# A hybrid attention and mLSTM block on 8 cores: the prefix steps reordered, and twelve extra matmuls in each of them

## The chip, the cores and the metric

The program runs on the 8 cores of one Trainium2 chip, four on each die. Every core runs the same program on its own data, with no exchange between cores. The metric is the device time of the slowest core in microseconds (us); lower is better.

## What is computed

One transformer layer over x of shape 4 x 8192 x 1024 in float32. Cut to what matters:

```python
h = rmsnorm(x, norm_pre_mix)
aq, ak, av, mq, mk, mv, mo, mi, mf, gates = split(h @ w_in)       # 1024 -> 4360
attn_out = sliding_window_attention(rope(aq), rope(ak), av, sinks) # window 128
mq, mk = split(silu(causal_depthwise_conv(concat(mq, mk), conv_w, conv_b)))  # width 4
cell = mlstm_chunkwise(mq, mk, mv, mi + b_i, mf + b_f)             # chunks of 128, state carried
#   per chunk: b = cumsum(log_sigmoid(f)); m_loc = max(g - b + i)
#   C_new = exp(g + m - m_new) * C + exp(m_loc - m_new) * (kw^T v); the same for n; m_new = max(g + m, m_loc)
mlstm_out = sigmoid(mo) * head_rmsnorm(cell)
merged = g_attn * (attn_out @ w_ab) + g_mlstm * (mlstm_out @ w_mb)
x = x + rmsnorm(merged @ w_out, norm_post_mix)
h2 = rmsnorm(x, norm_pre_ffn)
gate, up = split(h2 @ w_ffn_in)                                    # 1024 -> 2 x 2816
x = x + rmsnorm((silu(gate) * up) @ w_ffn_out, norm_post_ffn)
```

## The kernel before, in words

Each core produces one half (4096 rows) of one of the four sequences. The mLSTM state runs through the whole sequence, so every core first runs over a *prefix* of 4096 rows for the state alone (the other half of the sequence, or zeros for a core with the first half), then over its own 4096 rows in full, and last over the same rows with the feed-forward part. So the program has three stretches: **prefix**, **main**, **FFN**.

Prefix and main go in tiles t of 256 rows, each made of two chunks g = 2t and 2t + 1 of 128 rows. The prefix has NP = 16 tiles. A loop `for s in range(-2, NP)` is software-pipelined: in step s TensorE (PE) projects tile t = s + 2 and updates the state with tile s. The same loop, with the same variables s, t and b (tile s exists), stands once in each engine's program (`pe_mix`, `act_mix`, `dve_mix`, `pool_mix`, and `sp_mix` for the DMA queue), and the order of the calls in it is written out by hand. Each engine works strictly in that order, and the engines meet only in semaphores: a producer counts `full` or a named semaphore up, a consumer waits for a count. PSUM has eight banks; six are a ring that each unit of PE's work takes in turn (`take`), and it waits until the bank's last reader has freed it. Banks 6 and 7 are not used in the prefix.

The work of one prefix step, with the names that are used below:

- SyncE's queue brings x rows into one of three buffers `xb` (`load_x(g)`, which waits for `head(g - 3)`), and float32 weights into four staging buffers (`load_later(j)`, which waits for an earlier cast).
- `square_x` (ScalarE, ACT) sums the squares of a chunk of x, `rstd_x` (GpSimd, POOL) makes the inverse root, `head` (VectorE, DVE) scales x to `h_sb` in bf16. This is made for the next tile (nx = t + 1).
- `turn_h(g)` (PE) transposes `h_sb` of a chunk, eight 128x128 blocks; `evict_h` (ACT) copies the result to `hT`.
- `proj_kvg` (PE) makes the gates' 8 columns, `kvg` (DVE) adds the bias. `log_f` (ACT: Exp, then Ln, which needs a table load) makes log f; `cumsum` (PE) sums it; `alpha` (DVE) writes `ab`; `turn_ab` (PE) transposes it; `running_max` (DVE, eight small dependent instructions) carries the maximum m from chunk to chunk; `decay` (ACT), `to_spread` (DVE) and `spread` (PE) bring it to all partitions; `log_w` (DVE) and `exp_w` (ACT) make the weights of the keys.
- `proj_mqk(t, m)` (PE, eight matmuls of 260 columns) projects 128 of the q and k columns; in the prefix only m = 2 and 3 (k). `conv(t, m)` (DVE) is the convolution of width 4, four dependent instructions; `tanh_c` (ACT, needs the tanh table) and `silu` (DVE) finish it.
- `turn_mk(g)` (PE) transposes k, `proj_tok("MV", g)` (PE, eight matmuls of 512 columns) projects v, `evict_kt` and `evict_mv` (ACT) copy them out, `weigh_v(g)` (POOL) weights v, `state_in(g)` (PE) multiplies, and `state(g)` (DVE) adds to the state.
- `cast(j)` (POOL) scales and rounds a staged piece of weights, two pieces a step.

The first tile that the main stretch needs (t = 16) is projected in step s = 14 with q and more of k as well, and s = 15 projects nothing. The main loop begins with `scores`, line L420.

All matmuls of the projections are recorded at one line, L287, since a helper issues them; they are told apart by their operands and shapes: 128x8 is `proj_kvg`, 128x260 is `proj_mqk`, 128x512 is a token projection. L300 is `turn_h`, L345 is `turn_ab`, L351 and L352 are `spread`.

## Time and profile before

| | |
|---|---|
| median of 3 runs | 2550.74 us (2573.3, 2550.74, 2398.19) |
| profiled execution, its own time | 2396.26 us |
| its span, slowest core | 2394.4 us (cores 2388.7 to 2394.4) |
| PE busy | 2078.5 us, 87% |
| DVE, ACT, POOL busy | 988.9, 840.8, 948.1 us |
| mean granted clock of PE, by core | 0.932 to 0.942 of full speed |

The span runs from the first to the last instruction, and the profiled execution's own time is 1.9 us more. Busy shares are of the whole span: the three stretches have different limits, so a stretch has to be read by itself. The prefix ends near 384 us, when the main loop's first `scores` start, and the FFN begins near 1400 us.

### The profile page before, as it was taken

What the parts mean: (1) busy time and instruction counts of PE and PEld (TensorE: products, weight loads), DVE (VectorE), ACT (ScalarE), POOL (GpSimd) and SP (SyncE); (2) the same over time, 40 slices, a digit from 0 to 9 for tenths busy, and PEclk for the clock granted to TensorE, in tenths of its full rate; (3) what the DMA queues carried; (4) which work ended last, traced back from release to release, by engine and by line L of the source; (5) the groups of instructions that cost most, each with busy time, mean ns of one, the idle gap of its engine ahead of it and who ended that gap; (6) DMA issues with size and microseconds to landing.
All of it is one profiled execution on the core that took longest, in us unless ns stands there. A gap on an engine that the chain in (4) does not pass through costs nothing. (4 is left out here: it accounts for less than half of the span.)

```text
span 2394.4 us, 44921 instructions; the slowest of 8 cores (2388.7 to 2394.4 us)
## 1 busy us (share of the span) xinstructions
PE 2078.5 (87%) x13801; PEld 1189.9 (50%) x13801; DVE 988.9 (41%) x2455; ACT 840.8 (35%) x1907; POOL 948.1 (40%) x1342
## 2 busy tenths in 40 slices
PE   2666664799999999999999839699999999999998
PEld 1333342566666666666666614244444444444443
DVE  3554454666666666666665312121222121212121
ACT  2554433444444444444444322122222222212111
POOL 3555546766555565655556432110111111110102
PEclk7777777899999999999999969799999999999999
DMA  6333333111111111111011179730202021211101
GB/s 177 106 110 123 112 91 99 38 56 56 56 56 56 56 56 56 55 52 50 30 38 46 45 155 153 114 97 18 88 19 88 28 79 36 71 45 62 44 27 53
DMA packets 77543, 167.50 MB, mean 70 GB/s; under 512 B 8192, under 2 KB 36352, under 8 KB 77184
## 3 DMA queue, kind: packets, MB, share of 16 engines
q1 hardware_dynamic: 51440, 147.32, 19.6%
q0 software_dynamic: 25872, 17.30, 5.6%
q8 instruction: 120, 1.97, 0.3%
q14 instruction: 111, 0.91, 0.1%
HBM read 148.35 MB, written 33.55 MB: 76 GB/s over the span
## 5 line engine op out<-in xcount | busy, mean ns | idle before, releaser
L1762 PE MATMUL PS<-f_h2T,f_Wfi 128*128 128x512 bf16 x2816 | 617.0, 380 | 4.0 <-DMA f_Wfi<-w_fi 2.6
L1762 PEld LDWEIGHTS PS<-f_h2T,f_Wfi 128*128 128x128 bf16 x2816 | 274.8, 98 | 332.5 <-issue 9.6
L287 PE MATMUL PS<-hT,Wi 128*128 128x256 bf16 (+1 forms) x2816 | 351.1, 278 | 0.6 <-DVE Wi L979 0.5
L1805 PE MATMUL PS<-f_Wfo,f_actT 128*128 128x512 bf16 x1408 | 311.4, 383 | 18.7 <-DMA f_Wfo<-w_fo 18.7
L287 PE MATMUL PS<-Wi,hT 128*128 128x512 bf16 (+2 forms) x1800 | 316.0, 321 | 2.2 <-ACT hT L740 1.0
L1876 DVE TENSOR_TENSOR f_actT<-f_sg,PS 128x512 bf16<-128x512 bf16 x176 | 120.6, 686 | 456.1 <-PE PS L1762 412.2
L287 PEld LDWEIGHTS PS<-hT,Wi 128*128 128x128 bf16 x2816 | 276.5, 100 | 58.3 <-issue 7.2
L1805 PEld LDWEIGHTS PS<-f_Wfo,f_actT 128*128 128x128 bf16 x1408 | 138.2, 98 | 190.6 <-issue 27.4
L1839 ACT ACTIVATE f_sg<-PS 128x512 bf16<-128x512 f32 x176 | 104.3, 596 | 363.8 <-PE PS L1762 362.3
L287 PEld LDWEIGHTS PS<-Wi,hT 128*128 128x128 bf16 x1800 | 141.5, 101 | 132.0 <-issue 41.9
L1887 DVE SCALAR_TENSOR_TENSOR f_r<-PS,f_yst,f_gains 128x512 f32<-128x512 f32 x64 | 45.1, 746 | 308.5 <-POOL f_yst L1727 308.5
L1719 POOL TENSOR_SCALAR f_hst<-f_hst 128x1 f32<-128x1 f32 x32 | 6.7, 210 | 379.2 <-ACT f_junk L1817 379.2
L1073 DVE SCALAR_TENSOR_TENSOR cacc<-PS,convw_s,cacc 128x256 f32<-128x256 f32 x288 | 139.2, 483 | 32.8 <-DVE cacc L1073 1.8
L1725 POOL TENSOR_TENSOR f_yst<-f_yst 128x1 f32<-128x1 f32 x32 | 6.2, 192 | 367.0 <-ACT f_junk L1854 367.0
L300 PE MATMUL PS<-idb_s,h_sb 128*128 128x128 bf16 x512 | 50.9, 259 | 111.5 <-DVE h_sb L984 108.9
L1449 POOL TENSOR_TENSOR mergedT<-prb 128x256 bf16<-128x256 f32 x128 | 92.9, 726 | 129.1 <-DVE prb L1172 127.0
L1854 ACT ACTIVATE f_junk<-PS 128x512 bf16<-128x512 f32 x64 | 38.2, 597 | 300.2 <-PE PS L1805 300.2
L773 ACT ACTIVATE tg<-PS 128x512 bf16<-128x512 f32 x128 | 76.2, 595 | 175.8 <-PE PS L287 174.9
L287 PE MATMUL PS<-Wo,mergedT 128*128 128x512 bf16 x512 | 119.0, 387 | 14.1 <-DVE rsq L1186 9.2
L1375 POOL TENSOR_TENSOR Vp<-mvb,ew 128x516 bf16<-128x516 bf16 x64 | 69.6, 1087 | 148.7 <-ACT mvb L746 136.9
L1172 DVE SCALAR_TENSOR_TENSOR prb<-tg,PS 128x512 f32<-128x512 bf16 x128 | 87.4, 682 | 90.6 <-PE PS L287 88.9
L300 PEld LDWEIGHTS PS<-idb_s,h_sb 128*128 128x128 bf16 x512 | 39.7, 116 | 124.9 <-issue 120.4
(168 smaller groups left out, 3014.1 us busy)
## 6 DMA issues: line engine op xcount, KB each, us to landing
xb<-xp SPq DMA_DIRECT2D x32, 512.0 KB, 4.2
xb<-xm SPq DMA_DIRECT2D x32, 512.0 KB, 4.0
xr<-xm SPq DMA_DIRECT2D x32, 512.0 KB, 4.8
out<-xr SPq DMA_DIRECT2D x32, 512.0 KB, 2.8
f_xh<-out SPq DMA_DIRECT2D x32, 512.0 KB, 6.5
f_xr<-out SPq DMA_DIRECT2D x32, 512.0 KB, 4.3
out<-f_xr SPq DMA_DIRECT2D x32, 512.0 KB, 2.7
f_Wfi<-w_fi POOLq DMA_DIRECT2D x22, 512.0 KB, 27.4
```

What stands on the lines that cost most here:

```text
L287: ins = e.matmul(out_ap, lhsT=l, rhs=r, start=(i == 0), stop=(i == n - 1))
L300: ins = e.transpose(B[:, k * 128:(k + 1) * 128], h_sb[g % 2][:, k * 128:(k + 1) * 128], idb[:])
L773: e.activation(out=tg[i % 2][:], in_=P[:, 0:2 * T1], func=AF.Tanh, scale=0.5).then_inc(f, 1)
L1073: ins = STT(out=y, in0=P[:, 1 + j:1 + j + T1], scalar=convw[:, m, j:j + 1], in1=y, op0=ALU.mult, op1=ALU.add)
L1172: STT(out=pr[i % 2], in0=tg[i % 2][:], scalar=1.0, in1=P[:, :], op0=ALU.add, op1=ALU.mult).then_inc(f, 1)
L1375: TT(out=Vp[g % 2][:, :, 0:129], in0=mvb[g % 2][:, :, 0:129], in1=bc(ew[t % 2][:, 0, c * 4:c * 4 + 4], 2, 129), op=ALU.mult).then_inc(vp_d ...
L1449: TT(out=mergedT[:, ob, :], in0=pr[i % 2][:, 0:T1], in1=pr[i % 2][:, T1:2 * T1], op=ALU.add).then_inc(mg_done, 1)
L1762: ins = e.matmul(RING[u % NR], lhsT=l, rhs=r, start=(i == 0), stop=(i == n - 1))
L1805: ins = e.matmul(RING[u % NR], lhsT=actT[:, jb, c * 128:(c + 1) * 128], rhs=Wfo[:, jb, nh * 512:(nh + 1) * 512], start=(jb == 0), stop=(jb ...
L1839: e.activation(out=sg[jb % 2][:], in_=RING[u % NR], func=AF.Silu).then_inc(rfree[u % NR], 1)
L1876: e.tensor_tensor(out=actT[:, jb, :], in0=sg[jb % 2][:], in1=RING[u % NR], op=ALU.mult).then_inc(rfree[u % NR], 1)
L1887: e.scalar_tensor_tensor(out=r2[nh], in0=RING[u % NR], scalar=yst[:, g % 8, 3:4], in1=gains2[:, 1, nh * 512:(nh + 1) * 512], op0=ALU.mult, ...
```

## The change

Nothing of the computation changes. The prefix loop is written in another order on all five queues, and PE gets matmuls whose result nobody reads:

- `warm(n)` issues n matmuls of 128x512 into bank 6, with no wait: `warm(8)` ahead of `proj_kvg` and `warm(4)` ahead of `turn_ab`, in steps s > 0.
- `cumsum(t)` and `turn_ab(t)` move from the next step into the step that projects tile t, behind `spread`; `alpha(t)` and `running_max(t)` move with them on DVE, `log_f(t)` moves to the front of ACT's step, and `ab` gets two buffers.
- On DVE, `conv(t, 3)` moves directly behind `conv(t, 2)`, the first `head` ahead of the convolutions and the second behind the first `silu`.
- `state_in` and `state` of a step's second chunk move to the start of the next step.
- `square_x` writes its unused elementwise result to `aoT` instead of `h_sb`, so it no longer waits for `turn_h`; `head` has that wait now.
- POOL's `weigh_v` moves behind the first `cast` and, for the second chunk, behind the second `rstd_x`.
- The weight pieces are loaded four pieces ahead of their cast instead of in the same step, and the weight loads stand behind and between the loads of x.

```diff
-            ab = sb("ab", [128, 2, 8], F32)
+            ab = [sb("ab%d" % i, [128, 2, 8], F32) for i in range(2)]
...
+                def warm(n):
+                    for i in range(n):
+                        e.matmul(PS[6][:, :], lhsT=onesb[:], rhs=Wi[:, i % 8, C_MV:C_MV + 512], start=True, stop=True)
...
                     if a:
                         turn_h(2 * t)
+                    if b:
+                        turn_mk(2 * s)
+                    if a:
                         turn_h(2 * t + 1)
-                    if 0 <= s + 1:
-                        cumsum(s + 1)
-                    if b:
-                        turn_mk(2 * s)
+                    if s > 0:
+                        state_in(2 * s - 1)
+                    if b:
                         turn_mk(2 * s + 1)
-                        proj_tok("MV", 2 * s, C_MV)
-                    if 0 <= s + 1:
-                        turn_ab(s + 1)
+                    if s > 0:
+                        warm(8)
...
+                    if a:
+                        cumsum(t)
+                    if b:
+                        proj_tok("MV", 2 * s + 1, C_MV)
+                        state_in(2 * s)
+                    if s > 0:
+                        warm(4)
+                    if a:
+                        turn_ab(t)
...
                 def square_x(g):
                     e.wait_ge(x_in[g % 3], 16 * (g // 3 + 1))
-                    if g >= 2:
+                    if g >= 4:
+                        e.wait_ge(x_rs, g - 3)
+                    if g < 2 * NP + 4:
+                        junk = aoT[g % 2][:].rearrange("p a b -> p (a b)")
+                        if g >= 2:
+                            e.wait_ge(x_ssq, g - 1)
+                    else:
+                        junk = h_sb[g % 2][:]
                         b, u = at["hT", g - 2]
                         e.wait_ge(full[b], u + 1)
...
                 def head(g):
                     e.wait_ge(x_rs, g + 1)
+                    if 2 <= g < 2 * NP + 4:
+                        b, u = at["hT", g - 2]
+                        e.wait_ge(full[b], u + 1)
...
+                for j in range(NSTG):
+                    load_later(j)
                 for s in range(-2, NP):
-                    for j in range(*load_at[s]):
-                        load_later(j)
+                    j0, j1 = load_at[s]
                     if 2 * s + 9 <= 2 * NP + 1:
                         load_x(2 * s + 9)
+                    if j0 < j1:
+                        load_later(j0 + NSTG)
                     if 2 * s + 10 <= 2 * NP + 1:
                         load_x(2 * s + 10)
+                    for j in range(j0 + 1, j1):
+                        load_later(j + NSTG)
```

On PE, one prefix step in the middle stands before as follows, from the step's two `turn_h` (L300) on; L338 is `cumsum`, L358 is `turn_mk`, L368 is `state_in`:

```order
L300 MATMUL PS<-idb_s,h_sb 128x128 x16
L338 MATMUL PS<-lfp,trif_s 128x8
L358 MATMUL PS<-idb_s,mqkT 128x128 x4
L287 MATMUL PS<-Wi,hT 128x512 x8
L345 MATMUL PS<-idf_s,ab 4x128 x4
L287 MATMUL PS<-Wi,hT 128x8 x16
L287 MATMUL PS<-Wi,hT 128x512 x8
L368 MATMUL PS<-Vp,ktm 64x129 x4
L287 MATMUL PS<-hT,Wi 128x260 x8
L351 MATMUL PS<-Rm,onesf_s 128x8
L352 MATMUL PS<-Rm,sel_s 128x12
L287 MATMUL PS<-hT,Wi 128x260 x8
```

The gates' transposition L345 stood ahead of the projections of its step. After the change the first part of the same step on PE is this; L472 is `warm`:

```order
L300 MATMUL PS<-idb_s,h_sb 128x128 x8
L358 MATMUL PS<-idb_s,mqkT 128x128 x2
L300 MATMUL PS<-idb_s,h_sb 128x128 x8
L368 MATMUL PS<-Vp,ktm 64x129 x4
L358 MATMUL PS<-idb_s,mqkT 128x128 x2
L472 MATMUL PS<-Wi,onesb_s 128x512 x8
L287 MATMUL PS<-Wi,hT 128x8 x16
L287 MATMUL PS<-hT,Wi 128x260 x8
L287 MATMUL PS<-Wi,hT 128x512 x8
L287 MATMUL PS<-hT,Wi 128x260 x8
```

and the second part this:

```order
L351 MATMUL PS<-Rm,onesf_s 128x8
L352 MATMUL PS<-Rm,sel_s 128x12
L338 MATMUL PS<-lfp,trif_s 128x8
L287 MATMUL PS<-Wi,hT 128x512 x8
L368 MATMUL PS<-Vp,ktm 64x129 x4
L472 MATMUL PS<-Wi,onesb_s 128x512 x4
L345 MATMUL PS<-idf_s,ab 4x128 x4
```

The projections of k now follow the transposes with only the warm matmuls and the gates between, and `cumsum` and `turn_ab` close the step. On DVE, the same step before, from the three dependent instructions of `conv(t, 2)` on (L1073; L1062 is `log_w`, L1081 `silu`, L1094 `state`, L984 `head`, L1030 `alpha`):

```order
L1073 SCALAR_TENSOR_TENSOR cacc<-PS,convw_s,cacc 128x256 x3
L1062 TENSOR_TENSOR d<-ab,PS 128x16
L1063 COPY fs<-PS 128x12
L1081 SCALAR_TENSOR_TENSOR mqkT<-ctanh,cacc 128x256
L1071 TENSOR_SCALAR cacc<-PS,convw_s,convb_s 128x256
L1073 SCALAR_TENSOR_TENSOR cacc<-PS,convw_s,cacc 128x256 x3
L1094 SCALAR_TENSOR_TENSOR Cst<-Cst,fs,PS 128x129 x2
L984 TENSOR_SCALAR h_sb<-xb,xrs 128x1024
L1081 SCALAR_TENSOR_TENSOR mqkT<-ctanh,cacc 128x256
L1030 TENSOR_TENSOR ab<-PS,gb 128x8
```

and after (L1008 is `head`, L1105 `silu`, L1118 `state`, L1054 `alpha`, L1061 the first of `running_max`):

```order
L1008 TENSOR_SCALAR h_sb<-xb,xrs 128x1024
L1095 TENSOR_SCALAR cacc<-PS,convw_s,convb_s 128x256
L1097 SCALAR_TENSOR_TENSOR cacc<-PS,convw_s,cacc 128x256 x3
L1095 TENSOR_SCALAR cacc<-PS,convw_s,convb_s 128x256
L1097 SCALAR_TENSOR_TENSOR cacc<-PS,convw_s,cacc 128x256 x3
L1086 TENSOR_TENSOR d<-ab,PS 128x16
L1087 COPY fs<-PS 128x12
L1054 TENSOR_TENSOR ab<-PS,gb 128x8
L1055 COPY ab<-PS 128x8
L1105 SCALAR_TENSOR_TENSOR mqkT<-ctanh,cacc 128x256
L1008 TENSOR_SCALAR h_sb<-xb,xrs 128x1024
L1118 SCALAR_TENSOR_TENSOR Cst<-Cst,fs,PS 128x129 x2
```

Both convolutions now follow each other, with no `silu` between them, and the second `head` follows the first `silu`.

## Rows read from the trace of the kernel before

**Rows 1.** Stretches: us, busy PE, PEld, DVE, ACT, POOL, clock, DMA share, GB/s

```profile
60.90:337.00 276.10, 179.58 (x1269) 103.67 (x1269) 141.15 (x467) 134.30 (x254) 147.43 (x159) 0.76 0.38 115
440.00:800.00 360.00, 336.74 (x2907) 234.04 (x2908) 227.02 (x606) 172.54 (x447) 213.83 (x324) 0.98 0.17 53
```

**Rows 2.** Single prefix steps, from second `turn_h` to second `turn_h`, same columns

```profile
80.47:99.92 19.45, 12.56 (x91) 7.10 (x91) 9.68 (x34) 9.53 (x19) 11.53 (x15) 0.76 0.36 108
...
215.74:234.59 18.85, 11.55 (x91) 6.88 (x92) 10.09 (x34) 9.54 (x19) 10.43 (x11) 0.86 0.36 113
...
312.64:337.06 24.42, 15.93 (x100) 9.40 (x100) 11.65 (x38) 9.85 (x20) 10.09 (x10) 0.71 0.44 134
```

**Rows 3.** Waits, 0 to 440 us: total, times, longest

```profile
PE PS L300 <- DVE h_sb L984: 108.9, 19, 17.7
DVE hp L1037 <- PE PS L345: 75.1, 17, 5.1
```

**Rows 4.** PE in order of time: start, us, instructions, idle before and releaser

```profile
215.74 1.01 PE L300 MATMUL PS<-idb_s,h_sb 128*128 128x128 bf16 x8 [4.63 <-DVE h_sb L984]
...
217.60 2.95 PE L287 MATMUL PS<-Wi,hT 128*128 128x512 bf16 x8
220.48 1.04 PE L345 MATMUL PS<-idf_s,ab 128*4 128x128 f32 x8
221.45 2.30 PE L287 MATMUL PS<-Wi,hT 128*128 128x8 bf16 x24
...
223.92 1.07 PE L287 MATMUL PS<-hT,Wi 128*128 128x260 bf16 x8
226.60 0.36 PE L351 MATMUL PS<-Rm,onesf_s 128*128 128x8 f32 x2 [1.61 <-DVE Rm L1056]
...
234.59 1.01 PE L300 MATMUL PS<-idb_s,h_sb 128*128 128x128 bf16 x8 [5.17 <-DVE h_sb L984]
```

**Rows 5.** DVE in the same step, in order of time

```profile
221.63 0.41 DVE L1037 TENSOR_REDUCE hp<-PS 4x2 f32<-4x256 f32 x1 [3.91 <-PE PS L345]
...
224.82 0.90 DVE L984 TENSOR_SCALAR h_sb<-xb,xrs 128x1024 bf16<-128x1024 f32 x1
...
227.01 1.66 DVE L1073 SCALAR_TENSOR_TENSOR cacc<-PS,convw_s,cacc 128x256 f32<-128x256 f32 x3
...
230.62 0.43 DVE L1081 SCALAR_TENSOR_TENSOR mqkT<-ctanh,cacc 128x256 bf16<-128x256 bf16 x1 [1.80 <-ACT ctanh L780]
...
233.70 0.74 DVE L984 TENSOR_SCALAR h_sb<-xb,xrs 128x1024 bf16<-128x1024 f32 x1
```

**Rows 6.** Half microseconds of that step, columns of Rows 1

```profile
224.50:225.00 0.50, 0.49 (x5) 0.19 (x2) 0.46 (x3) 0.50 (x3) 0.50 (x1) 1.00 0.00 0
...
232.50:233.00 0.50, 0.00 (x0) 0.00 (x0) 0.40 (x2) 0.00 (x0) 0.00 (x0) 1.00 0.00 0
...
233.50:234.00 0.50, 0.00 (x0) 0.00 (x0) 0.50 (x3) 0.43 (x2) 0.00 (x0) 0.50 0.00 0
```

**Rows 7.** The chain that ended last, pieces by start: a piece of the FFN

```profile
1597.77 17.27 PE PS L1762 x80
```

**Rows 8.** ACT in order of time: `evict_h` twice, `square_x`, `tanh_c`'s table load

```profile
216.57 1.92 ACT L740 ACTIVATE hT<-PS 128x1024 bf16<-128x1024 bf16 x2
...
221.20 1.05 ACT L732 ACTIVATE h_sb<-xb 128x1024 bf16<-128x1024 f32 x1
...
228.80 1.28 ACT L780 ACT_TABLE_LOAD   x1 [3.18 <-DVE cacc L1073]
```

**Rows 9.** POOL in order of time: `rstd_x`'s root, the step's two casts

```profile
223.05 0.57 POOL L1361 TENSOR_TENSOR xrs<-xrs,nhalf 128x1 f32<-128x1 f32 x1
223.60 3.54 POOL L1348 TENSOR_SCALAR Wi<-mergedT,gpre_s 128x512 bf16<-128x512 f32 x2
...
229.29 3.19 POOL L1348 TENSOR_SCALAR Wi<-prb,gpre_s 128x512 bf16<-128x512 f32 x2
```

**Rows 10.** The stretch with the most DMA traffic, columns of Rows 1

```profile
20.00:40.00 20.00, 5.13 (x40) 3.58 (x40) 10.54 (x28) 4.31 (x9) 0.74 (x3) 0.71 0.93 265
```

**Rows 11.** PE where the prefix ends: `cumsum` of step 15, `scores` of step 16

```profile
371.68 0.57 PE L338 MATMUL PS<-lfp,trif_s 128*128 128x8 f32 x2 [9.93 <-ACT lfp L789]
...
383.82 1.04 PE L420 MATMUL PS<-kT,qT 64*128 64x256 bf16 x8
```

More of the change, by code:

```diff
@@ L492, in pe_mix @@
                         proj_tok("q", 2 * t, C_AQ)
-                    if b:
-                        proj_tok("MV", 2 * s + 1, C_MV)
-                        state_in(2 * s)
-                    if t == NP - 1 or main:
-                        turn_qk(2 * t + 1 if t == NP - 1 else 2 * t)
-                    if main:
+                        turn_qk(2 * t)
                         proj_mqk(t, 0)
@@ L503, in pe_mix @@
                         proj_mqk(t, 2)
+                    if b:
+                        proj_tok("MV", 2 * s, C_MV)
+                    if a:
+                        proj_mqk(t, 3)
                     if 0 <= s + 1:
@@ L696, in sp_mix @@
                     if s == NP:
-                        for j in range(*load_at[s]):
+                        for j in range(load_at[s][0] + NSTG, NL):
                             load_later(j)
@@ L848, in act_mix @@
                         evict_h(2 * t)
[L849 removed]
                     if b:
                         evict_kt(2 * s)
[L852 removed]
+                    if a:
+                        evict_h(2 * t + 1)
+                    if nx:
+                        square_x(2 * nx)
+                    if s + 1 >= 0:
+                        decay(s + 1)
+                    if b:
+                        evict_kt(2 * s + 1)
+                    if a:
+                        log_f(t)
+                    if main:
+                        evict_qk(2 * t)
+                        tanh_c(t, 0)
+                        tanh_c(t, 1)
+                    if b:
                         evict_mv(2 * s)
                     if nx:
[L855 removed]
+                        square_x(2 * nx + 1)
+                    if a:
+                        tanh_c(t, 2)
                     if b:
                         evict_mv(2 * s + 1)
[L858 to L870 removed]
                     if s + 1 >= 0:
@@ L874, in act_mix @@
                         tanh_c(t, 3)
-                    if main:
+                    if t == NP - 1 or main:
                         evict_qk(2 * t + 1)
-                    if a:
-                        log_f(t)
                 for s in range(NP, NT + 2):
@@ L1207, in dve_mix @@
                     nx = s + 3 if s + 3 <= NP else (NP + 1 if s == NP - 1 else None)
+                    if s > 0:
+                        state(2 * s - 1)
                     if s + 1 >= 0:
-                        alpha(s + 1)
-                        running_max(s + 1)
+                        to_spread(s + 1)
                     if a:
@@ L1213, in dve_mix @@
                         kvg(2 * t + 1)
+                    if nx:
+                        head(2 * nx)
                     if main:
                         rope_q(2 * t)
-                    if nx:
-                        head(2 * nx)
-                    if b:
-                        state(2 * s)
-                    if s + 1 >= 0:
-                        to_spread(s + 1)
-                    if main:
                         conv(t, 0)
@@ L1230, in dve_mix @@
                         silu(t, 1)
+                    if a and not main:
+                        conv(t, 3)
                     if s + 1 >= 0:
@@ L1233, in dve_mix @@
                     if a:
+                        alpha(t)
                         silu(t, 2)
+                    if main:
                         conv(t, 3)
-                    if b:
-                        state(2 * s + 1)
                     if nx:
                         head(2 * nx + 1)
+                    if b:
+                        state(2 * s)
                     if a:
                         silu(t, 3)
+                        running_max(t)
+                    if s == NP - 1:
+                        state(2 * s + 1)
                 for s in range(NP, NT + 2):
@@ L1484, in pool_mix @@
                     j0, j1 = load_at[s]
-                    if b:
-                        weigh_v(2 * s)
                     if nx:
@@ L1490, in pool_mix @@
                         cast(j0)
+                    if main:
+                        add_k(2 * t)
+                        add_k(2 * t + 1)
+                        add_q(2 * t)
+                        add_q(2 * t + 1)
+                    if b:
+                        weigh_v(2 * s)
+                    if nx:
+                        rstd_x(2 * nx + 1)
+                    if b:
+                        weigh_v(2 * s + 1)
                     if a:
                         keep(t + 1)
-                    if b:
-                        weigh_v(2 * s + 1)
-                    if main:
-                        add_k(2 * t)
-                    if t == NP - 1 or main:
-                        add_k(2 * t + 1)
-                    if main:
-                        add_q(2 * t)
-                    if nx:
-                        rstd_x(2 * nx + 1)
-                    if main:
-                        add_q(2 * t + 1)
+                    if t == NP - 1:
+                        add_k(2 * t + 1)
                     for j in range(j0 + 1, j1):
```

33 lines of the change are left out of this document (8 added, 25 removed).

## The prediction, as it was made before the result

> **What bounds the kernel now.** I read the stretches first. The prefix takes 276 us from its third tile to its last, with PE busy 180 us of it at a mean granted clock of 0.76; the main stretch has PE busy 94% at 0.98 [rows 1]. The change touches the prefix alone, and the FFN and the main loop from its second step on keep their code. So the question is one number, the length of a prefix step, times 13: the second `turn_h` of tile 3 starts at 80.47 and that of tile 16 at 337.06, 256.6 us for 13 steps, 19.7 us each; a plain one takes 18.9 to 19.6, the last one, which also makes k of the attention, 24.4 [rows 2].
>
> No engine fills a step. In the one of 18.85 us PE is busy 11.6, DVE 10.1, ACT 9.5, POOL 10.4 [rows 2]. It is a loop through all of them, which the waits name: PE waits 108.9 us in all for `head`, DVE 75.1 us for `turn_ab` [rows 3]. In order of time: the second `turn_h` starts at 215.74, and behind it stand a `proj_tok` of 2.95 us and `turn_ab`, done at 221.5 [rows 4]; DVE sat idle 3.91 us for it and starts `running_max` at 221.63; in its fixed order follow `kvg`, the first `head` (224.82), the first convolution (226.4 to 228.7), 1.80 us of waiting for `tanh_c`, whose table load comes only when the convolution is done [rows 5, 8], the second convolution, and only then the second `head` at 233.70 [rows 5]. PE had nothing to do from 229.5 on, waits 5.17 us and starts the next `turn_h` at 234.59 [rows 4]. In that wait the granted clock falls: still 1.00 at 232.5, 0.50 at 233.5, that is 1.2 in place of 2.4 GHz [rows 6]. The next projection then runs partly at the lower level (2.95 us for eight matmuls, where eight at full clock take 1.73 [rows 4, 7]).
>
> **The change: what leaves the loop.** `running_max` and with it `turn_ab` no longer stand between `turn_h` and the convolutions, since they now end the step before; the convolutions follow each other, so the table load and `tanh` (1.28 + 0.42) run beside the second; `state` is out of the way. The loop from the end of one second `turn_h` (H) to the next is now, by durations of the trace: `state_in`, `turn_mk` and `warm(8)` 1.9 (in their shade `evict_h`, half of 1.92 [rows 8]), gates 0.4, `proj_mqk` 0.9 and 0.17 of its tail: H + 3.4. DVE's first `head` must go first; it waits for `evict_h`, `square_x` (1.15 with its accumulator's read) [rows 8] and `rstd_x` (0.9 with its two hand-overs, 0.57 of it the root [rows 9]) and ends at H + 4.2. Two convolutions of 2.3 each (1.66 for the last three instructions [rows 5]) end at H + 8.7, `log_w` and `alpha` at 9.2, `silu` 9.5, second `head` 10.2 (0.74 [rows 5]), `turn_h` 10.9.
>
> **PE's own work.** At full clock a 512-column matmul costs 17.27/80 = 0.216 us [rows 7]. Eight make 1.73; the gates 2.30 - 1.73 - 0.17 = 0.4; eight of 260 columns 0.9; `turn_ab` 1.0; `spread` 0.4 [rows 4]; a `turn_h` a quarter of 1.73, 0.45; `cumsum`, `turn_mk` and both `state_in` 0.9 together, an estimate from their spacing. The step: 0.9 + 0.4 + 1.8 + 3.5 + 1.0 + 0.4 + 0.9 = 8.9 us, and twelve warm matmuls 2.6 more: **11.5 us**. So PE's own row of work is longer than the loop of 10.9: PE becomes the bound, and most of the warm matmuls lie on its path, not in a wait. Of `warm(8)` about 0.7 us covers the wait for `evict_h`; `warm(4)` covers the wait for `alpha`, due at H + 9.2 as PE gets there at 9.3. Without them the step would be near 10.9. What they buy is that no wait of PE is long: the clock stays at 1.00, as in the main stretch, where PE is as dense on all eight cores [rows 1].
>
> **DVE and POOL.** DVE's busy 10.1 [rows 2] and some 0.8 between its dependent instructions make 10.9. POOL has 10.4 [rows 2] with casts of 3.54 and 3.19 [rows 9]; in its new order it starts `rstd_x` at H + 2.4, casts until 7.0, `weigh_v` and `rstd_x` until 9.0, waits for `evict_mv` until 9.3, and its second cast ends at 13.8 to 14.1, when the next step's `rstd_x` is due at 11.5 + 2.4 = 13.9. That is a third engine at its end. Bounds of a step are thus 11.5 below and, if the three add a wait to each other each time, about 13.5 above; I take **12.2**, nearer the lower, since each cross-wait worked out is 0 to 0.3 us.
>
> When POOL casts beside it, `head` takes 0.90, without it 0.74 [rows 5, 9], and POOL will now be busy 86% of a step. The Trainium skill (GPSIMD Engine Reference, section 1, Specifications) says that GpSimd shares its SBUF interfaces with VectorE, with contention for DVE's two-port modes and for two SBUF inputs. The trace agrees (0.90 against 0.74); were all of DVE's 10.9 us so stretched (a fifth), its step would be 13.1 and the time 2289.
>
> **DMA.** A step moves 1 MB of x and 1 MB of weights: at 12.2 us 172 GB/s, against 108 now [rows 2] and 265 reached once [rows 10]. Each x load has a whole step of slack, each weight load two. I cost it at nothing. If that cover is gone, it is 2.1 MB / 265 GB/s = 7.9 us, still below the step.
>
> **The ends.** Before tile 3 the two early steps gain from the shorter loop, but POOL's first cast waits for its DMA as before, and `warm` is absent: I take 9 us off 80.5 (bounds 2 and 12). From the second `turn_h` of tile 16 to `scores` it is 383.82 - 337.06 = 46.8 us now [rows 2, 11], with 9.93 us of PE waiting for `log_f`, which stood behind all four convolutions [rows 11]. After: q and k of the attention, six projections, `turn_qk` behind POOL's `add_q`, near 21 us; then step 15 with DVE's `running_max` at its start and one `weigh_v` at its end, near 12: 33 us, so 14 less (bounds 5 and 17). Main step 16 waits for POOL's casts as before, and I take nothing for it.
>
> **The sum.** 9 + 14 + 256.6 - (12 x 12.2 + 13.7 for the step with k of the attention) = 9 + 14 + 256.6 - 160.1 = 119.5 us. From the profiled execution's 2396.26 that gives **2277 us**. The median of the runs shown, 2550.74, lies 154 us higher, but the lowest, 2398.19, is within 0.1% of the profiled one, and it is this level that I forecast. The measurement tells 2% (48 us) from no change.
>
> **The rivals.** (a) *DVE and POOL drag the loop*: each waits for the other in every step, 13.5 to 14 us. For it: both stand within 0.6 us of the period. Against: the waits worked out are short. It costs 13 x 1.5 = 20 more: 2297.
>
> (b) *The clock stays below full* although PE is dense, because now all eight cores are. At 0.86, the best mean of a prefix step now [rows 2], PE's 11.5 become 13.4: 13 x 1.2 = 16 more, 2293; at 0.76 [rows 1] 15.1 and 2315. Against it stands 0.98 over 360 us of the main stretch [rows 1]. The Trainium skill (TensorE: Matmul & The Clock Gate, Part 1) says that dense matmuls on three cores of a die take the die to 1.95 GHz; by that the step would be 14.2 and the time 2303. This trace does not agree in its main stretch: 0.98.
>
> (c) *Slower than before.* The warm matmuls sit on PE's path, and if PE ran at 1.2 GHz throughout, its 11.5 us would be near 22, 2.3 more than a step's 19.7 now: 30 us in 13 steps and some 5 at the ends, 2431. It decides from a mean clock of 11.5/19.7 = 0.58; before, with a third of each step idle, it is 0.76.
>
> (d) *The change doesn't take effect*: another wait holds the step where it is, such as the DMA queue's order (a weight load that waits for a cast stands ahead of the x loads). The step then stays between 16 and 19: 2330 to 2370. Against: the waits in that queue are counts reached a step ahead.
>
> **Chances.** Forecast (11.5 to 13 us a step, 2264 to 2288) 0.60; (a) 0.20; (b) 0.10; (c) 0.03; (d) 0.07. The range takes the forecast's and (a)'s cases and the nearer half of (b), with the bounds of the ends: 2262 to 2308. Faster by over 2% (below 2348) are all but (c) and half of (d): 0.93; within 2% 0.05; slower by more, the worse part of (c), 0.02.
>
> **What would show it.** In the changed profile: prefix steps of 12.2 us with PE busy over 90% at a clock of 1.00; PE's wait for `head` gone from 108.9 to a few us; DVE's for `turn_ab` likewise; POOL busy near 86% of a step; `scores` at about 264 us. A step near 11 would mean that I overpriced the warm matmuls; a step over 13 with PE waiting for `head` that DVE or POOL bounds; one over 13 with PE busy and the clock below 1 is (b).

## The result, and the profile after

The changed kernel takes 2287.75 us (median of 2286.66, 2287.59, 2287.91 and 2291.15). The kernel before took 2398 us on the same chip. The ratio is 0.954, with a 95% interval of 0.952 to 0.956: 4.6% faster. Two of the three runs of before shown ahead (2573.3 and 2550.74) were disturbed ones, which the comparison leaves out. The forecast was 2277, range 2262 to 2308.

The profiled execution took 2286.66 us (span 2285.1), 109.6 less than before's 2396.26. The starts of the second `turn_h` of tiles 3 and 16 and of `scores` divide it: 80.47, 337.06 and 383.82 before, 73.84, 238.17 and 274.48 after. So the start gives 6.6 us, the 13 steps 256.6 - 164.3 = 92.3, the end 46.8 - 36.3 = 10.5. What follows `scores` takes 2010.6 us in both. The 6.6 us of the start are the least certain of the three: the kernels without and with twice the warm matmuls (below) do the same up to this point, and their profiles have it at 70.14 and 71.40.

Stretches and single steps after, with the columns of [rows 1]:

```profile
74.00:230.00 156.00, 148.12 (x1267) 90.75 (x1290) 130.48 (x419) 118.79 (x225) 134.83 (x141) 1.00 0.61 167
...
172.79:185.39 12.60, 11.68 (x101) 7.17 (x103) 10.47 (x34) 9.55 (x18) 10.89 (x12) 1.00 0.58 169
222.86:238.17 15.31, 12.98 (x111) 8.14 (x112) 13.29 (x43) 9.67 (x19) 11.73 (x11) 1.00 0.25 70
```

Twelve steps from 73.84 to 222.86 take 149.0 us, 12.4 each; PE is busy 95% of that stretch, at a granted clock of 1.00 where it was 0.76 [rows 1]; the last step takes 15.3. The waits of PE, 0 to 440 us, against [rows 3]:

```profile
PE PS L300 <- DVE h_sb L1008: 22.4, 3, 18.3
PE PS L345 <- DVE ab L1055: 14.2, 15, 4.2
```

The wait for `head` fell from 108.9 us in 19 places to 22.4 in 3, of which 18.3 is the one at the start. In its place stands a short wait of `turn_ab` for `alpha` in nearly every step. In order of time, against [rows 4], PE's step looks so:

```profile
171.11 1.03 PE L345 MATMUL PS<-idf_s,ab 128*4 128x128 f32 x8 [0.42 <-DVE ab L1055]
...
172.79 0.61 PE L300 MATMUL PS<-idb_s,h_sb 128*128 128x128 bf16 x8
...
181.97 1.04 PE L472 MATMUL PS<-Wi,onesb_s 128*128 128x512 bf16 x4
183.81 1.03 PE L345 MATMUL PS<-idf_s,ab 128*4 128x128 f32 x8 [0.80 <-DVE ab L1055]
184.77 0.62 PE L300 MATMUL PS<-idb_s,h_sb 128*128 128x128 bf16 x8
...
185.39 0.61 PE L300 MATMUL PS<-idb_s,h_sb 128*128 128x128 bf16 x8
```

PE has spent its four last warm matmuls and still waits 0.42 or 0.80 us. What it waits for is on DVE, in the same step (against [rows 5]):

```profile
177.40 1.04 DVE L1008 TENSOR_SCALAR h_sb<-xb,xrs 128x1024 bf16<-128x1024 f32 x1 [0.19 <-POOL xrs L1388]
178.36 0.53 DVE L1095 TENSOR_SCALAR cacc<-PS,convw_s,convb_s 128x256 f32<-128x256 f32 x1
...
181.59 1.66 DVE L1097 SCALAR_TENSOR_TENSOR cacc<-PS,convw_s,cacc 128x256 f32<-128x256 f32 x3 [0.48 <-DVE cacc L1095]
...
183.40 0.16 DVE L1055 COPY ab<-PS 128x8 f32<-128x8 f32 x1
183.47 1.11 DVE L1105 SCALAR_TENSOR_TENSOR mqkT<-ctanh,cacc 128x256 bf16<-128x256 bf16 x1
184.51 0.74 DVE L1008 TENSOR_SCALAR h_sb<-xb,xrs 128x1024 bf16<-128x1024 f32 x1
```

and before the first `head` stand ACT's `evict_h` (L761) and `square_x` (L753), and POOL's root (L1388):

```profile
175.88 0.21 ACT L753 ACTIVATION_READ_ACCUMULATOR aoT<-xb 128x1 f32 x1
...
185.54 1.02 ACT L761 ACTIVATE hT<-PS 128x1024 bf16<-128x1024 bf16 x1 [1.43 <-PE PS L300]
```

```profile
176.66 0.57 POOL L1388 TENSOR_TENSOR xrs<-xrs,nhalf 128x1 f32<-128x1 f32 x1
...
183.26 1.05 POOL L1402 TENSOR_TENSOR Vp<-mvb,ew 128x516 bf16<-128x516 bf16 x1 [0.80 <-ACT mvb L767]
```

That closes a loop. From the end of one second `turn_h` (173.40) both `evict_h` are done at 175.06 (1.66 us), `square_x` with its read at 176.09 (1.03), the root at 177.23 (1.14), the first `head` at 178.44 (1.21), both convolutions, `log_w` and `alpha` at 183.56 (5.12), the first `turn_h` starts behind `turn_ab` at 184.77 (1.21), and the second ends at 186.00 (1.23). The sum is 12.60 us, this step's own length. It would be that for any points taken between the two; what makes it a loop is that each engine stands idle until the one ahead of it is done. Over twelve steps PE waits for `alpha` in eleven, POOL for `square_x` and DVE for the root in ten each. None of PE's projections or warm matmuls is in it.

Read strictly, the second `turn_h` isn't in it either. ACT starts its first `evict_h` 0.15 us behind the end of the first `turn_h` (185.54 behind 185.39) and has no pause up to the end of `square_x`, so the loop runs from first `turn_h` to first `turn_h`, and ACT's two `evict_h` and one `evict_kt` fill 2.36 us of it. In nine of the twelve steps the view names another releaser of that `evict_h`, POOL's `keep` (L1392). By the kernel's counts it can't be: `evict_h` waits there for a `keep` of three steps before.

DVE's own row is nearly as long: 10.5 us busy in this step, and the rest mostly gaps between its dependent instructions. It waits for the root 4.1 us in twelve steps, 0.34 us each, so its row alone is near 12.1 us. The second `head` ends at 185.25, 0.14 ahead of the `turn_h` that it feeds. And two kinds of its instructions have grown. Groups by line, 74 to 222 us (columns: count, busy us, mean ns, idle before), after:

```profile
L1008 DVE TENSOR_SCALAR h_sb<-xb,xrs 128x1024 bf16<-128x1024 f32 x24 | 28.7, 1196 | 4.2 <-POOL xrs L1388 4.1
...
L1105 DVE SCALAR_TENSOR_TENSOR mqkT<-ctanh,cacc 128x256 bf16<-128x256 bf16 x24 | 12.2, 508 | 0.0
```

and before:

```profile
L984 DVE TENSOR_SCALAR h_sb<-xb,xrs 128x1024 bf16<-128x1024 f32 x15 | 12.0, 799 | 0.0
...
L1081 DVE SCALAR_TENSOR_TENSOR mqkT<-ctanh,cacc 128x256 bf16<-128x256 bf16 x16 | 6.7, 420 | 14.3 <-ACT ctanh L780 14.3
```

`head` went from 799 to 1196 ns, `silu` from 420 to 508: two of each a step, 0.97 us. That is the sum of their own durations; DVE's busy time a step rose by less, from 9.95 to 10.4 us. The 1.11 us `silu` at 183.47 lies beside POOL's `weigh_v` at 183.26.

At the prefix's end, against [rows 11]:

```profile
237.32 0.22 PE L325 MATMUL PS<-idb_s,qkr 128*128 128x128 bf16 x1 [1.51 <-POOL qkr L1408]
...
247.91 0.38 PE L324 MATMUL PS<-idb_s,qkr 128*128 128x128 bf16 x4 [3.08 <-POOL qkr L1414]
...
274.00 0.30 PE L368 MATMUL PS<-Vp,ktm 128*64 128x129 bf16 x4 [1.84 <-POOL Vp L1402]
274.48 0.63 PE L420 MATMUL PS<-kT,qT 64*128 64x256 bf16 x8 [0.17 <-issue]
```

The 9.93 us for `log_f` are gone; 3.08 us behind POOL's `add_q` and 1.51 behind its `add_k` stand there now.

### The profile page after: what moved, and what is told of

Same layout as the page of the kernel before. It is cut to its first block and busy times, and to the rows that moved or that the text cites. A ratio compares the mean times of both kernels' runs of the same rounds, so it can differ in the third digit from the quotient of the medians.

```text
span 2285.1 us, 45100 instructions; the slowest of 8 cores (2276.3 to 2285.1 us)
## 1 busy us (share of the span) xinstructions
PE 2050.1 (90%) x13767; PEld 1189.0 (52%) x13981; DVE 996.2 (44%) x2455; ACT 839.7 (37%) x1906; POOL 951.3 (42%) x1342
## 5 line engine op out<-in xcount | busy, mean ns | idle before, releaser
L287 PE MATMUL PS<-Wi,hT 128*128 128x512 bf16 (+2 forms) x1708 | 277.7, 303 | 15.1 <-issue 5.1
L1008 DVE TENSOR_SCALAR h_sb<-xb,xrs 128x1024 bf16<-128x1024 f32 x64 | 62.5, 976 | 96.7 <-POOL xrs L1388 96.6
L1760 POOL TENSOR_TENSOR f_xr<-f_xr,f_r 128x512 f32<-128x512 f32 x64 | 79.6, 1266 | 34.7 <-DVE f_r L1913 34.7
L287 PEld LDWEIGHTS PS<-Wo,mergedT 128*128 128x128 bf16 x512 | 49.4, 99 | 75.6 <-issue 20.8
```

The source lines that it names most:

```text
L287: ins = e.matmul(out_ap, lhsT=l, rhs=r, start=(i == 0), stop=(i == n - 1))
L1008: TS(out=h_sb[g % 2][:], in0=xb[g % 3][:], scalar1=xrs[:, g % 4:g % 4 + 1], scalar2=None, op0=ALU.mult).then_inc(h_done, 1)
L1760: e.tensor_tensor(out=xr[g % 2][:, nh * 512:(nh + 1) * 512], in0=xr[g % 2][:, nh * 512:(nh + 1) * 512], in1=r2[nh], op=ALU.add).then_inc(y ...
```

## Experiments

Two theories stood against each other at first. By the prediction PE's 11.5 us of work, 2.6 of it warm, bound the step. By the other, which the profile after suggested, DVE's row of work did, and the warm matmuls lay in PE's slack. Ratios are to the kernel before on the same chip, with the 95% interval; the changed kernel's is 0.9541 [0.9518, 0.9564]. All steps are counted from second `turn_h` to second `turn_h`.

### The warm matmuls: none, twice as many, and in the old order

```diff
-                    if s > 0:
-                        warm(8)
...
-                    if s > 0:
-                        warm(4)
```

> The changed kernel without its warm matmuls, all else as it is. If the twelve matmuls lie on PE's path and the clock holds without them, the prefix step falls from 12.4 us towards the loop's 11 to 11.6: time 2273 to 2279 us. If DVE bounds the step and the clock holds, nothing moves: 2287 us, PE waiting some 3 us a step. If they hold the clock up, PE's waits grow to 3 us a step, its granted clock falls towards the 0.76 of before, and the step grows to 13 or 14 us: 2297 to 2310 us.

Measured: 2289.53 us, 0.9545 [0.9526, 0.9563], not to be told from the kernel with them: the second of the three cases as to the time, though the clock did not hold. The prefix's clock falls to 0.93, in single microseconds to 0.50, the lower of the two levels:

```profile
74.00:230.00 156.00, 127.93 (x1099) 80.54 (x1098) 127.51 (x406) 116.03 (x219) 131.08 (x136) 0.93 0.59 163
...
162.00:163.00 1.00, 1.00 (x3) 0.30 (x2) 0.26 (x2) 0.74 (x2) 0.97 (x2) 0.50 0.33 41
```

There eight matmuls of `proj_tok` take 3.46 us in place of 1.89, and PE waits again for `hT` and `alpha`:

```profile
160.51 0.34 PE L287 MATMUL PS<-Wi,hT 128*128 128x8 bf16 x8 [0.85 <-ACT hT L757]
...
161.75 3.46 PE L287 MATMUL PS<-Wi,hT 128*128 128x512 bf16 x8
...
169.23 1.03 PE L345 MATMUL PS<-idf_s,ab 128*4 128x128 f32 x8 [0.58 <-DVE ab L1051]
...
181.91 1.83 PE L345 MATMUL PS<-idf_s,ab 128*4 128x128 f32 x8 [1.77 <-DVE ab L1051]
```

The slow projection costs little, as it lies beside the loop: DVE waits 0.25 us for the second projection of k behind it. Where the low clock meets `turn_ab` (1.83 in place of 1.03) it costs more; that step is 13.9 us long. The twelve steps take 12.7 us each (70.14 to 222.28), 0.26 more than with the warm matmuls, some 3 us in all, which the comparison (4 to 5 us either way) can't resolve. So the warm matmuls are not on the path, and what they buy is about 3 us in this profile, too little to show in the times.

```diff
-                        warm(8)
+                        warm(16)
...
-                        warm(4)
+                        warm(8)
```

> The changed kernel with 16 and 8 warm matmuls a step in place of 8 and 4. PE's work is then 11.5 + 2.6 = 14.1 us a step at full clock. If PE's work is near the bound, the step goes to 14.1 to 14.3 us, 1.8 more in 13 steps and a little at the ends: 2311 to 2314 us. If PE has slack of more than 1 us in the step that the profile doesn't show, it comes out below 2300 us.

Measured: 2311.56 us, 0.9643 [0.9627, 0.966], 24 us slower than with twelve. A step is 14.28 us and PE has no idle time in it. It falls in the forecast's first case, and it measures PE's own work: 14.28 - 24 x 0.216 = 9.1 us, where the prediction had 8.9; with twelve it is 11.7, less than the step of 12.4. Two of the cores (columns of [rows 1]):

```profile
80.00:230.00 150.00, 148.69 (x1181) 87.42 (x1199) 108.58 (x349) 99.89 (x189) 114.78 (x120) 1.00 0.52 151
...
80.00:230.00 150.00, 150.00 (x1198) 86.86 (x1197) 107.99 (x351) 99.87 (x190) 114.00 (x117) 1.00 0.50 148
```

Of the other six, five show 150.00 and one 148.64, all at a clock of 1.00. With all eight cores this dense the clock stayed at its full 2.4 GHz for 150 us. Half of the cores run their prefix on zeros, so the FFN is the better witness. In the changed kernel's own profile PE is busy 696 us or more of the 700 there on every core, and all show 1.00; this is the core with the least:

```profile
1500.00:2200.00 700.00, 696.47 (x3314) 322.98 (x3380) 151.45 (x205) 158.85 (x297) 98.56 (x164) 1.00 0.15 53
```

The Trainium skill (TensorE: Matmul & The Clock Gate, Part 1) says that a die with dense matmuls on three cores goes to 1.95 GHz, all-zero and all-ones operands excepted. These rows do not agree, and for these executions the measurement decides.

The warm matmuls alone, in the old order, eight ahead of the second `turn_h` and four ahead of `spread`:

```diff
                         turn_h(2 * t)
+                    if s > 0:
+                        warm(8)
+                    if a:
                         turn_h(2 * t + 1)
...
+                    if s > 0:
+                        warm(4)
                     if 0 <= s + 1:
                         spread(s + 1)
```

> The kernel before in its old order, with warm matmuls alone: eight ahead of the second turn_h of a step, where PE waits 5 us, and four ahead of spread, where it waits 1.6 us. If the clock is a large part of what the change gains, the prefix runs at a clock near 1.00 and its step falls by 1.5 to 2.5 us, 2365 to 2378 us. If the order alone gains, the time stays within 0.3% of before, 2390 to 2400 us. If eight matmuls don't bridge the wait of 5 us, the clock still falls and nothing moves either.

Measured: 2397.49 us, 0.9992 [0.9981, 1.0003], with

```profile
74.00:230.00 156.00, 117.21 (x824) 63.38 (x822) 80.87 (x264) 75.58 (x144) 85.97 (x96) 0.87 0.39 109
```

The mean clock rises from 0.76 to 0.87 and the time stays, but this is the third case rather than the second. The eight matmuls don't bridge the wait, and the projection between `turn_h` and `turn_ab`, which the old loop holds, still runs slowly:

```profile
176.00 0.61 PE L300 MATMUL PS<-idb_s,h_sb 128*128 128x128 bf16 x8 [3.28 <-DVE h_sb L993]
...
177.65 3.46 PE L287 MATMUL PS<-Wi,hT 128*128 128x512 bf16 x8
```

So this run shows that warm matmuls alone bring nothing in the old order, not what a full clock would have brought there. That the gain comes with the order is shown by the kernel without warm matmuls, which has all of it. How much of it is the slow projection's leaving the loop (2.95 us before against 1.73 at full clock) no run separates.

### The loop: a shorter convolution, a `head` on another engine

One tap of each convolution left out in the prefix:

```diff
-                    for j in range(1, 4):
+                    for j in range(1, 3 if t < NP else 4):
```

> The changed kernel, with the convolution's last tap left out in the prefix (t < 16): the state of the prefix is then that of a convolution of width 3. It takes 2 x 0.55 = 1.1 us a step from DVE and nothing from PE. If DVE's row of work bounds the step at 12.4, it falls to PE's 11.5 to 11.7, 9 to 11 us less in 13 steps: 2276 to 2279 us. If PE's row of work or POOL's bounds it, the time stays at 2286 to 2288 us.

> The changed kernel without its warm matmuls and with the last tap of the prefix's convolution left out (the prefix's state is then that of a convolution of width 3). With three taps and the warm matmuls the step is 11.8 us with PE busy 98% of it. If the warm matmuls then lie on PE's path, leaving them out gives a step of 11.3 us, 2268 us. If what they hold off, the lower clock, costs more than they do once DVE is lighter, the time is above the 2274.7 us of three taps with them: 2278 to 2290 us.

Measured: 2274.74 us, 0.9487 [0.9469, 0.9506] with the warm matmuls, 2275.32 us, 0.9498 [0.948, 0.9517] without. Taking 1.1 us from DVE in a step shortens the kernel by 13 us (0.9541 to 0.9487), as the first case said and a little more; so the step hangs on DVE's chain and not on PE. The steps with warm matmuls shrink only from 12.4 to 11.81, all alike, because there PE's own 11.7 becomes the bound:

```profile
74.00:230.00 156.00, 152.89 (x1316) 93.03 (x1314) 123.84 (x406) 121.27 (x233) 139.92 (x146) 1.00 0.58 167
```

Without them they are 12.0 on average, between 11.7 and 12.3, with PE busy 131 of 156 us at a clock of 0.95, and the time lies between the two cases of the forecast. What holds those steps is not settled; POOL, busy 138 of 156 us, and the lower clock are both candidates.

Next the second `head` of each step moved from DVE to ACT, behind `exp_w`, with the computation complete:

```diff
 # ACT
                     if s + 1 >= 0:
                         exp_w(s + 1)
+                    if nx:
+                        head_a(2 * nx + 1)    # activation Copy, scale=xrs
 # DVE
-                    if nx:
-                        head(2 * nx + 1)
```

> The changed kernel, with the second head of every prefix step made by ACT instead of DVE, behind exp_w. DVE's row loses 1.2 us on average, ACT's gains 1.05. If DVE alone bounds the step, it falls from 12.4 to PE's 11.7 and the time to 2277 to 2280 us. If a lighter DVE only hands the bound to ACT or POOL, whose rows are then 11 us each with waits, the time stays above 2283 us.

Measured: 2280.91 us, 0.952 [0.9501, 0.9538], between the two cases and within the intervals of the changed kernel. DVE's busy time in 74 to 230 us falls from 130.5 to 116.9 us, but the step only from 12.42 to 12.33. DVE has idle pieces now:

```profile
157.91 0.15 DVE L1076 TENSOR_TENSOR hp<-mst,hp 4x1 f32<-4x1 f32 x1 [0.46 <-DVE mst L1083]
...
160.23 0.97 DVE L1019 TENSOR_SCALAR h_sb<-xb,xrs 128x1024 bf16<-128x1024 f32 x1 [0.39 <-POOL xrs L1397]
...
165.79 0.15 DVE L1066 COPY ab<-PS 128x8 f32<-128x8 f32 x1
...
167.71 0.56 DVE L1116 SCALAR_TENSOR_TENSOR mqkT<-ctanh,cacc 128x256 bf16<-128x256 bf16 x1 [0.92 <-ACT ctanh L808]
```

This separates DVE's whole row from the loop through it. The same seven pieces as above, from the end of `turn_h` at 155.99 to the next at 168.34, are 1.81 + 1.03 + 1.16 + 1.21 + 4.74 + 1.22 + 1.18 = 12.35 us, while DVE stood idle in between: in each of twelve steps it waits for `tanh_c` (11.4 us in all) and for the root (7.0). PE still waits for `alpha` in eleven of them. So the loop through `turn_ab` holds the step even when DVE's row doesn't. The few us that this version gains come mostly from elsewhere: the profiled execution reached tile 3 at 68.9 us, 5 sooner, where the kernel without warm matmuls, whose DVE row is unchanged, was 4 sooner. The 13 steps give 1.9 us and the end 0.5. The same without the warm matmuls:

> The changed kernel with the second head of a prefix step on ACT and without the warm matmuls. DVE's row is then some 11.3 us and PE's 8.9 at full clock. If the warm matmuls bound the step once DVE is lighter, it falls from 11.9 to 11.4 and the time to 2272 to 2276 us. If POOL's and ACT's rows with their waits are the next bound, it stays at 2279 to 2284 us, as it did with three taps.

Measured: 2281.18 us, 0.9527 [0.951, 0.9544], clock 0.94, against 0.952 with them. This is the second case by its time. Three pairs (0.9545 and 0.9541, 0.9498 and 0.9487, 0.9527 and 0.952) thus agree: with the twelve matmuls taken out the median is 0.04 to 0.11% longer, each time within the intervals of about 0.2%.

### POOL beside DVE

`weigh_v` of the prefix written with one input tensor and a scalar for each partition, four instructions for one:

```diff
-                    TT(out=Vp[g % 2][:, :, 0:129], in0=mvb[g % 2][:, :, 0:129], in1=bc(ew[...], 2, 129), op=ALU.mult)
+                        for h in range(4):
+                            ins = TS(out=Vp[g % 2][:, h, 0:129], in0=mvb[g % 2][:, h, 0:129], scalar1=ew[...], op0=ALU.mult)
```

> The changed kernel, with POOL's weigh_v in the prefix made of four one-input instructions (a scalar for each head) in place of one with two inputs. POOL's own row grows by about 0.8 us a step. If it is the two-input instruction that stretches DVE's head from 0.74 to 1.53 us and silu from 0.41 to 1.11 us, these go back, DVE's row loses 0.7 to 1 us, and the time falls to 2276 to 2281 us unless POOL then bounds it. If any POOL work beside it does that, head stays at a mean of 1.2 us and the time at 2287 us or above.

Measured: 2309.5 us, 0.964 [0.9612, 0.9668], 22 us slower: a step of 13.8 us. The groups, 74 to 222 us:

```profile
L1406 POOL TENSOR_SCALAR Vp<-mvb,ew 128x129 bf16<-128x129 bf16 x82 | 53.8, 672 | 0.0
...
L1008 DVE TENSOR_SCALAR h_sb<-xb,xrs 128x1024 bf16<-128x1024 f32 x21 | 18.2, 868 | 19.9 <-POOL xrs L1388 19.8
...
L1105 DVE SCALAR_TENSOR_TENSOR mqkT<-ctanh,cacc 128x256 bf16<-128x256 bf16 x20 | 8.3, 417 | 0.0
```

`head` is back from 1196 to 868 ns and `silu` from 508 to 417. The second `head` of a step lies beside `weigh_v` in both versions, and takes about 1.53 us beside the instruction with two inputs (nine of the twelve), 0.75 beside those with one:

```profile
170.17 0.75 DVE L1008 TENSOR_SCALAR h_sb<-xb,xrs 128x1024 bf16<-128x1024 f32 x1 [0.60 <-POOL xrs L1388]
```

The first `head` lies beside a cast in both and keeps its 0.75 to 1.04 us. So it is POOL's instruction with two inputs that stretches DVE's most. The Trainium skill (GPSIMD Engine Reference, section 1, Specifications) says that GpSimd shares its SBUF interfaces with VectorE, with contention for DVE instructions in a two-port mode or with two SBUF inputs. The trace agrees for `silu`, which reads two: 1.11 against 0.41 us. But the four instructions cost POOL 2.7 us a chunk in place of 1.1, POOL is busy 150.5 of 156 us, and DVE waits 19.8 us for its root. The bound moved to POOL, the proviso that the expectation had made.

### From the kernel before: which move makes the gain

The second `head` moved ahead of the convolutions on DVE, nothing else:

```diff
+                    if nx:
+                        head(2 * nx + 1)
                     if a:
                         conv(t, 2)
...
-                    if nx:
-                        head(2 * nx + 1)
```

> The kernel before with one move: the second head of a prefix step goes ahead of the convolutions on DVE, all else in the old order and no warm matmul. If the 5 us that PE waits for that head were the core of the old step, it falls from 19.7 to about 15: the loop is then running_max, kvg, heads, both convolutions with the wait for tanh between them, alpha, turn_ab. 2396 less 13 x 4.5 less 4: 2334 us, more than half of the whole gain. If turn_ab and running_max at the step's start hold it anyway, the step stays above 18 us: over 2374 us.

Measured: 2466.36 us, 1.0293 [1.027, 1.0317], slower by 3%. That is in the second case's range (over 2374), but not by its mechanism. PE:

```profile
155.58 0.61 PE L300 MATMUL PS<-idb_s,h_sb 128*128 128x128 bf16 x8 [1.25 <-DVE h_sb L984]
164.63 0.56 PE L338 MATMUL PS<-lfp,trif_s 128*128 128x8 f32 x2 [8.44 <-ACT lfp L789]
```

and ACT, whose `log_f` (L788, L789) stands behind both `tanh_c` (L780):

```profile
157.78 1.28 ACT L780 ACT_TABLE_LOAD   x1 [6.99 <-DVE cacc L1073]
...
162.40 0.42 ACT L780 ACTIVATE ctanh<-cacc 128x256 bf16<-128x256 f32 x1 [2.80 <-DVE cacc L1073]
...
164.28 0.21 ACT L789 ACTIVATE lfp<-lfp 128x8 f32<-128x8 f32 x1
164.40 1.92 ACT L740 ACTIVATE hT<-PS 128x1024 bf16<-128x1024 bf16 x2
```

`head` came early and PE's wait for it shrank to 1.25 us, but DVE waited some 3 us for its root, the convolutions came later, and on ACT `tanh_c`, `log_f` and `evict_h` behind them: 8.44 us of PE's time. The wait for `head` was the last of several, not the only hold.

So `log_f` too was moved, on ACT ahead of `tanh_c`, and on POOL the roots ahead of the casts:

```diff
 # ACT
+                    if a:
+                        log_f(t)
                     if main:
                         tanh_c(t, 0)
 # POOL: for j in range(j0, j1): cast(j) after both rstd_x
```

> The kernel before with its prefix order kept on PE, and three moves elsewhere: on DVE the second head ahead of the convolutions, on ACT log_f directly behind the second square_x instead of behind both tanh_c, on POOL the second rstd_x ahead of both casts. With head moved alone the step was 23.4 us: PE waited 8.4 us for log_f, and DVE 3 us for rstd_x. If those two waits are what an early head runs into, the step is now about 15.2 us (running_max, kvg, heads, both convolutions with 1.8 us for tanh between, silu, alpha, turn_ab) and the time 2335 to 2345 us, about half of the change's gain without its new order on PE. If the place of turn_ab and running_max on PE and DVE holds the step, it stays at 18 us or more: above 2370 us.

Measured: 2381.47 us, 0.9942 [0.992, 0.9963], against 2335 to 2345 in the first case and above 2370 in the second: 14 us of the 110. The next wait is for a PSUM bank that a convolution still reads:

```profile
172.54 0.37 PE L358 MATMUL PS<-idb_s,mqkT 128*128 128x128 bf16 x2 [4.09 <-DVE cacc L1073]
```

With the two unused banks added to the ring in the prefix:

```diff
-                        ring[0] = (b + 1) % 6
+                        ring[0] = (b + 1) % nring[0]    # 8 in the prefix, 6 behind it
```

> The kernel before with the second head, log_f and rstd_x early as in the run before, and with all eight PSUM banks in the prefix's ring instead of six. There PE waited 4.1 us a step at its second turn_mk for a bank that the second convolution had to free. If the bank is what kept the old order of PE at 18.7 us, the step falls to about 15 us and the time to 2330 to 2345 us. If another wait takes its place, with turn_ab ahead of the step's projections and running_max ahead of the convolutions as before, the step stays above 17.5 us: above 2365 us.

Measured: 2359.58 us, 0.9851 [0.9834, 0.9869], between the two cases: 36 us of the 110, with a clock of 0.89 in 74 to 230 us. A step is 17.4 us, and the wait is again another one:

```profile
166.07 1.03 PE L346 MATMUL PS<-idf_s,ab 128*4 128x128 f32 x8 [3.83 <-DVE ab L1034]
```

`turn_ab` waits for `alpha`, which stands behind both convolutions, and the projections of k, which the next convolutions need, stand behind `turn_ab`. That is what the change unties by closing the step with `cumsum` and `turn_ab` and putting the projections at its front. The remaining 74 us thus belong to the rest of the change: that part, the convolutions back to back, `state_in` and `state` moved, `square_x` freed of `turn_h`, `weigh_v` and the weight loads in new places. None of these was tried as an edit of its own, so that the order on PE has the largest share is argued from this wait and not shown.

### Behind the prefix

After the change the largest wait between 250 and 400 us is `PE PS L398 <- DVE mo_out L1185`, 27.2 us in two pieces. In the version with `head` on ACT, POOL's eight casts of main step 16 were moved behind its work for that step:

```diff
-                    if s == NP:
-                        for j in range(load_at[s][0], load_at[s][0] + 4):
-                            cast(j)
...
                         keep(u + 1)
+                    if s == NP:
+                        for j in range(load_at[s][0], load_at[s][0] + 4):
+                            cast(j)
```

> The changed kernel with the second head of a prefix step on ACT, and with POOL's eight casts of main step 16 in later places: four behind its second rstd_x and keep, four at its end. Before and after, PE waits 16.6 and 10.6 us in that step for DVE and POOL work queued behind the casts. If those waits are the casts' alone, 10 to 20 us go: 2262 to 2271 us. If the casts only come to stand ahead of what step 17 needs, under 4 us: 2277 to 2281 us.

Measured: 2277.66 us, 0.9514 [0.9499, 0.9529]. The waits of PE there:

```profile
PE PS L398 <- DVE mo_out L1196: 11.5, 2, 5.9
PE PS L430 <- POOL diag L1434: 11.0, 2, 6.2
```

27.2 us became 11.5 and a new 11.0, which is the second case: the casts came to stand ahead of other work. It is the fastest version with the whole computation, 0.27% below the changed kernel in ratio; the intervals overlap, and against 0.952 for the version that it was made from it is within the noise.

## Why the prediction was right in the time and wrong in the bound

The time lies in the range, 10.7 us above the forecast; the change of the profiled execution was -109.6 us where the forecast had -119.5. By its steps:

- **The start**, 9 us (bounds 2 and 12): 6.6. **The end**, 14 us (5 and 17): 10.5. It took 36.3 us in place of 33, with PE's waits of 3.08, 1.31 and 1.84 us for POOL and DVE in it. Both forecasts were too good, both inside their bounds; `scores` start at 274.5, not 264.
- **The step**, 12.2 us: 12.4, and the last 15.3 in place of 13.7, where PE waits 1.51 us for `add_k`. Together 4.2 us.
- **"PE becomes the bound, and most of the warm matmuls lie on its path, not in a wait"**: wrong. PE's work was priced well (8.9 without and 11.5 with warm matmuls, measured 9.1 and 11.7), but it is not the bound: without the twelve the time is the same, and with a tap less on DVE it falls by 13 us. The step is 12.4 us where PE's work is 11.7.
- **"Without them the step would be near 10.9"**: wrong, 12.7. The step of the working that failed is the loop. It was closed through the second `head` (10.2, then `turn_h` 10.9). But the change puts `turn_ab` ahead of both `turn_h`, so the loop closes through `alpha`, which the same working had at 9.2: with 1.21 for `turn_ab` and 1.23 for two `turn_h`, as in the step shown, that gives 11.6, already more than PE's 11.5. The rest is 0.8 us by which the first `head` ends later (5.0 in place of 4.2) and 0.1 in the convolutions: 12.6. Of the 0.8, 0.7 are ACT's `evict_h`, done 1.66 us behind H where the working had half of 1.92. The number 12.2 came out near by luck: it was set above a wrong bound by a margin for cross-waits.
- **DVE's row of 10.9**: near 12.1. It is busy 10.4 us of it, not 10.1, with `head` and `silu` stretched, and the gaps between dependent instructions, `running_max` above all, are 1.7 us, not 0.8.
- **POOL near its end, 86%**: right, 134.8 of 156 us. **DMA at nothing**: nothing speaks against it, at 167 GB/s.
- **Plain steps of 18.9 to 19.6 us before**: in the trace they run from 18.7 to 19.7, which changes nothing.
- **The clock stays at 1.00 with them**: right as a fact (0.93 without) but worth about 3 us.

Of the rivals, (a), DVE and POOL drag the loop, came nearest to what happened: DVE waits for POOL's root in ten of twelve steps, and POOL stretches DVE's instructions. But it costs 0.34 us of waiting a step, the step came to 12.4, not 13.5, and `turn_ab`, `turn_h` and ACT are in the loop too. (b) and (c), a clock below full, did not come: 1.00 on all cores from 80 to 220 us. (d) did not come for the change as a whole, but the three partial versions of the kernel before all show it: one wait takes another's place. The forecast asked the right question (one step times 13), yet it read the old step as a loop that only the late `head` closed. There were at least four holds in it, by the waits of those three versions: `head`, `log_f` behind `tanh_c`, the bank ring, and `turn_ab` ahead of the projections.

## What to carry to other kernels

When a change fills PE's waits, first write the loop with every instruction that now stands ahead of the point where it closes, on each engine in its order; matmuls that only keep the clock up are worth what the loop holds of PE's work, here `turn_ab` and `turn_h`, and not more. A wait named in the profile is the last to be released: moving its producer forward in one queue may expose or even lengthen the next (here 3% slower), so moves in several queues have to be judged together. Relieving an engine whose row is full brings next to nothing while a loop of the same length runs through it and the others; the test is to shorten a piece of the loop. And a releaser that a view names is worth a look at the counts in the code, as POOL's `keep` shows here.

## What the runs showed of the hardware

- A bf16 `silu` of 128x256 on DVE takes 0.41 us alone and up to 1.11 beside POOL's multiplication of two tensors of 128x516; a `head` of 128x1024 takes 0.74 alone and 1.53 beside it, but 0.75 beside POOL's multiplication of one tensor by a scalar.
- On POOL four multiplications of 128x129 by a scalar for each partition take 4 x 0.67 us, the same work as one instruction with two tensors 1.1.
- Without warm matmuls the granted clock fell to 0.50 in the prefix where the last idle pieces of PE ahead of it were 0.37 and 0.85 us; one step later, behind pieces of 0.41 and 0.85 us, it stayed at 1.00. With PE dense on all eight cores (busy 99% and more over 700 us) it stayed at 1.00.
- ACT makes a `head` in 1.15 us, where DVE takes 0.75 to 1.04 beside a cast of POOL's.
